# Moving VectorE's wait for the turned h1 rows, and three small instructions, behind the first product-key pick

## The chip, the cores and the metric

The kernel runs on the 8 cores of one Trainium2 chip. Each core computes 64 of the 512 tokens of one encoder layer. The metric is the device time of the slowest core, in microseconds (us). Each core has five engines with instruction streams of their own (TensorE or PE, VectorE or DVE, ScalarE or ACT, GpSimd or POOL, SyncE or SP), which wait for one another through semaphores, and 16 DMA engines.

## The reference, cut to what matters

After attention, Hyena and the second LayerNorm the layer ends with a product-key retrieval over 16384 experts of one neuron each:

```python
q = (hf @ wq).reshape(T, PEER_HEADS, PEER_QDIM)          # 8 heads
s1, s2 = scores of the two halves of q against 128 subkeys each
v1, i1 = lax.top_k(s1, 16); v2, i2 = lax.top_k(s2, 16)
sc, ci = lax.top_k(all 256 sums of v1 and v2, 16)
e = i1[ci // 16] * 128 + i2[ci % 16]                     # 16 experts of each head
g = softmax(sc)
a = einsum('tkd,td->tk', U[e], h)                        # 2048-long dot products
w = g * gelu(a)
out = einsum('tk,tkd->td', w, V[e])
h = LN(alpha * h + out)
```

For every token 8 x 16 = 128 rows of U and as many of V, 8 KB each, are fetched from HBM by index.

## The kernel before, in words

A core holds its 64 tokens twice on the 128 partitions, once for each of two heads, so the 8 heads are 4 groups g = 0 to 3, and a partition has 4 x 16 = 64 picks. One indirect DMA on GpSimd's queue fetches one row of 2048 floats for every partition (1 MB). There are 128 of them: n = 0 to 63 from U (`peer_u`), n = 64 to 127 from V (`peer_v`). They go round a ring of nine buffers (`expert_rows_x` twice, `expert_rows_2` and `_3`, `expert_rows_idft`, `wq_in_work`, and `expert_rows_w_out` three times).

Around the change the order is that in which the code is written, engine by engine.

- TensorE (`Routing.tensor`, L1617) makes the queries in four chunks. Chunk 0 (`first_chunk`, L1604 and L1605) is followed by its turn and the scores (L1639); then TensorE turns the new h1 back to rows (`SecondNorm.rows`, L1515 to L1522, 32 small matmuls in four quarters); then come chunks 1 to 3 (`chunk`, L1608, matmuls L1613), each with its scores. `routing.used` counts the chunks that are done.
- ScalarE (`Routing.scalar`) copies the scores of each chunk out of PSUM (L1659), which releases `pick` of that group. After the scores of chunk 0 it copies the four quarters of the h1 rows (`keep_rows`, L1528), each of which counts `h1_ready` up; 4 is all of them. Chunk 1 waits for the first of these.
- VectorE finishes the turned h1 (L1477, L1484). Before the change it then waits for `h1_ready` 4, and runs `set_halves` (L1902 to L1904: a constant, and two 128 x 128 matrices that the last norm's matmuls and the ScalarE function that is loaded ahead of it want at the very end). Then follow for each group `pick` (L1688 to L1717: two rounds of maximum, index and replace, the sums of candidates, and the indices) and a number of `dot` (L1825), 8, 16, 16 and 24 of them. A dot multiplies a fetched row by h1 and sums it; it reads the h1 rows. A pick reads only the scores.
- GpSimd issues the gathers in order (`gather`, L1788 to L1799). Gather 0 waits for the picks of group 0, gather 16 for those of group 1, and so on. Gather 5 waits for `routing.used` 2, the end of chunk 1, since the buffers from there on hold blocks of `peer_wq`. A gather from n = 9 on waits until VectorE has used the row nine before it.
- SyncE loads `peer_wq`: its last four blocks (1 MB each, `wq_in_w_out`) go out when chunk 0 is done.

Of the kernel before, what the change touches and what calls it, by code (L numbers as in the profile page):

```python
# [1958 lines left out]
def mixing_and_experts_stage(nc, at, a, v_tok, x1_tok, x2, mixT, gain, attn_halves, consts, dft, G, dft_landed,  # L1959
# [3 lines left out]
    with Scope(nc, 0, last=True) as s, ExitStack() as scopes:  # L1963

        def place(name):
            return scopes.enter_context(Scope(nc, at[name]))
# [19 lines left out]
        second = SecondNorm(s, mid, mixing, acc, x1, h1, hT, hT_split, consts)  # L1986
# [20 lines left out]
        experts = Experts(s, place("G"), small, ring, acc, h1, routing, consts)  # L2007
# [3 lines left out]
        @block.sync  # L2011
        def _(sp):
            def load_w_out(*ks):
                for k in ks:
                    sp.dma_start(w_out[k], a["w_out"][k]).then_inc(mixing.landed[k], 16)

            def load_wq(*ns):
                for n in ns:
                    sp.dma_start(wq[n], a["peer_wq"][n].rearrange("p (x c) -> p x c", x=4)).then_inc(routing.w_landed[n], 16)

            for m in (2, 3):
                convs.load_spectrum(sp, a["spectra"], m)
            sp.dma_start(idft[:, :, :], a["idft"]).then_inc(convs.idft_landed, 16)
            for m in range(4, 2 * LongConvs.NP):
                convs.load_spectrum(sp, a["spectra"], m)
                if m < 10:
                    load_w_out(m - 4)
                if m == 11:
                    load_wq(4)

            sp.wait_ge(convs.gated, 16)
            second.load_params(sp, a)
            load_w_out(6)

            sp.wait_ge(convs.u_ready, LongConvs.NP + 4)
            load_wq(8)

            sp.wait_ge(convs.u_ready, 2 * LongConvs.NP)
            load_w_out(7)
            load_wq(9)  # L2040

            sp.wait_ge(convs.multiplied, 2 * LongConvs.NP)
            load_wq(11)

            sp.wait_ge(mixing.back_ready, 2)
            load_wq(0, 1, 2, 3)
            routing.load(sp, a)

            sp.wait_ge(mixing.out_ready, 4)
            load_wq(5, 6, 7)  # L2050

            sp.wait_ge(second.turned, 4)
            load_wq(10)

            sp.wait_ge(routing.used, 1)
            load_wq(12, 13, 14, 15)

            sp.wait_ge(routing.used, Routing.NH)
            experts.load_params(sp, a)
            experts.store(sp, a["out"], stored)  # L2060
# [54 lines left out]
        @block.vector  # L2115
        def _(dve):
            link = Chain(dve, chain).link
            for kind, i in LongConvs.READS:
                (convs.multiply if kind == "piece" else convs.gate)(dve, i)
                if (kind, i) == ("piece", 12):  # L2120
                    mixing.norm.set_eps(dve)
                    second.norm.set_eps(dve, 1e-5 / ALPHA ** 2)
                    mixing.gate(dve, 0)
                if (kind, i) == ("piece", 13):
                    mixing.normalise(dve, link, 0)

            dve.wait_ge(convs.y_ready, 2 * LongConvs.NP - 1)
            convs.combine(dve, 2 * LongConvs.NP - 1)
            mixing.gate(dve, 1)
            mixing.normalise(dve, link, 1)  # L2130
            second.vector_first(dve, link, lambda q: q < 3 and routing.split_low(dve, q + 1))
            second.vector_second(dve)
            dve.wait_ge(second.h1_ready, 4)

            experts.set_halves(dve, link)
            dots = iter(range(PICKS))
            for g, n_dots in ((0, 8), (1, 16), (2, 16), (3, 24)):
                routing.pick(dve, link, g)
                for _ in range(n_dots):
                    experts.dot(dve, next(dots))  # L2140
            experts.split_last(dve, link)
            routing.normalise(dve, link)
            experts.accumulate(dve, link)
            experts.vector_norm(dve, link)
# [195 lines left out]
```

## Time and profile before

The runs shown have a median of 1050.39 us (1049.64 to 1050.79). The profiled execution took 1051.6 us.

| core | 0 | 1 | 2 | 3 | 4 | 5 | 6 | 7 |
|---|---|---|---|---|---|---|---|---|
| span in us | 1035.2 | 1040.7 | 1034.2 | 1041.7 | 1049.2 | 1042.7 | 1042.5 | 1050.1 |

| engine of core 7 | busy us | share of the span |
|---|---|---|
| PE | 634.7 | 60% |
| DVE | 689.2 | 66% |
| ACT | 246.8 | 24% |
| POOL | 400.6 | 38% |
| queue of GpSimd's gathers | 134.23 MB | 37.3% of 16 DMA engines |

A span is the time from a core's first instruction to its last. All times of a trace count from the start of the core's own span. TensorE's clock is shown as the part of full speed (2.4 GHz) that was granted, 1.00 or 0.50. The row "idle before, releaser" of an instruction tells how long its engine had nothing to do and which event let it go on. The DMA share is the mean busy share of the core's 16 DMA engines.

### The profile page before, as it was taken

To read this page: it belongs to the slowest core of one execution; us is meant where nothing else is said; L and a number is where in the kernel's file an instruction comes from. 1 tells how busy PE (TensorE), PEld (TensorE's weight loads), DVE (VectorE), ACT (ScalarE), POOL (GpSimd) and SP (SyncE) were. 2 spreads that over 40 slices of the span, in tenths; PEclk is the share of its full clock that TensorE was granted. 3 is DMA by queue.
4 is the path that set the end of the run, shared out by engine and by line. 5 is a ranking of instruction groups with operands and counts; after the bars stand their busy time and mean duration, and the time that the engine had idled before them with its cause. 6 is when DMAs were issued, how large, how long until landed. Compare 5 with 4: busy or idle time off the path is not lost.

```text
span 1050.1 us, 9238 instructions; the slowest of 8 cores (1034.2 to 1050.1 us)
## 1 busy us (share of the span) xinstructions
PE 634.7 (60%) x2646; PEld 459.2 (44%) x2646; DVE 689.2 (66%) x946; ACT 246.8 (24%) x384; POOL 400.6 (38%) x241
## 2 busy tenths in 40 slices
PE   2999979999999999899999998500000000000004
PEld 0666779888877777788863643100000000000001
DVE  5778745554454376386764625888989787777775
ACT  1567624443344354210012211210101010000000
POOL 2355440000000000065532007474858656777770
PEclk9999988999999999988899969855555555555556
DMA  8446246544533445385245447999999999999995
GB/s 234 107 137 192 102 160 215 173 146 149 158 123 124 157 151 165 136 291 219 73 157 214 164 161 245 318 350 346 334 336 338 339 339 340 344 333 340 344 338 192
DMA packets 49605, 238.51 MB, mean 227 GB/s; under 512 B 6409, under 2 KB 11849, under 8 KB 29588
## 3 DMA queue, kind: packets, MB, share of 16 engines
q0 software_dynamic: 18608, 134.23, 37.3%
q1 hardware_dynamic: 30948, 103.70, 30.6%
q8 instruction: 22, 0.36, 0.1%
q14 instruction: 27, 0.22, 0.1%
HBM read 227.95 MB, written 9.96 MB: 227 GB/s over the span
## 4 chain that ended last, share of the span: by engine, by line
DMA 25%; PE 15%; DVE 7%; issue 6%; POOL 5%; DVEq 0%; ACT 0%; POOLq 0%; ACTq 0%
DMA expert_rows_w_out<-peer_v,picks 7%; PE mixing_acc L1249 5%; DMA wq_in_work<-peer_v,picks 5%; DMA wq_in_work<-peer_u,picks 5%; DMA expert_rows_x<-peer_v,picks 5%; PE mixing_acc L1260 3%; PE mixing_acc L1413 2%; DMA expert_rows<-peer_u,picks 2%; DMA expert_rows_w_out<-peer_u,picks 2%; POOL expert_rows_w_out L1799 2%; DVE expert_sums L1856 1%; PE mixing_acc L1353 1%; POOL expert_rows L1799 1%; PE mixing_acc L1522 1%; POOL expert_rows_x L1799 1%
## 5 line engine op out<-in xcount | busy, mean ns | idle before, releaser
L244 PE MATMUL mixing_acc<-ones_sb 128*128 128x128 f32 x48 | 6.9, 304 | 351.0 <-DVE expert_sums L1856 351.0
L244 PEld LDWEIGHTS mixing_acc<-ones_sb 128*128 128x128 f32 x48 | 6.5, 214 | 351.8 <-issue 351.7
L1307 POOL TENSOR_TENSOR products<-products,imaginary_part 128x512 f32<-128x512 f32 x15 | 19.1, 1272 | 344.7 <-DVE products L1288 344.7
L887 PE MATMUL in_acc<-h0T_split,in_w_split 128*128 128x512 f32 (+1 forms) x320 | 123.3, 385 | 7.0 <-DVE in_w_split L146 3.7
L889 PE MATMUL in_acc<-h0T_split,in_w_split 128*128 128x512 f32 (+1 forms) x320 | 123.0, 384 | 0.0
L888 PE MATMUL in_acc<-h0T_split,in_w_split 128*128 128x512 f32 (+1 forms) x320 | 122.9, 384 | 0.0
L146 DVE TENSOR_TENSOR in_w_split<-raw_weights,in_w_split 128x1024 fp32r<-128x1024 f32 x86 | 101.8, 1221 | 32.1 <-ACT in_w_split L140 31.9
L140 ACT ACTIVATE in_w_split<-raw_weights 128x1024 fp32r<-128x1024 f32 x88 | 89.1, 1052 | 25.1 <-DMA raw_weights<-w_in 22.8
L887 PEld LDWEIGHTS in_acc<-h0T_split,in_w_split 128*128 128x128 f32 x320 | 63.1, 197 | 19.6 <-issue 8.7
L888 PEld LDWEIGHTS in_acc<-h0T_split,in_w_split 128*128 128x128 f32 x320 | 63.0, 197 | 10.4
L889 PEld LDWEIGHTS in_acc<-h0T_split,in_w_split 128*128 128x128 f32 x320 | 62.9, 197 | 10.3
L518 PE MATMUL filter_spectrum_acc<-taps_sum_difference,filter_dft 128*128 128x256 f32 x256 | 65.2, 404 | 3.6 <-DVE spectrum_piece L618 3.6
L1249 PE MATMUL mixing_acc<-v_tok,dft 128*128 128x256 f32 x256 | 65.1, 419 | 1.1 <-PEq L766 1.1
L1029 DVE TENSOR_TENSOR edges<-edge_taps,in_acc 128x7 f32<-128x7 f32 x16 | 2.6, 163 | 92.0 <-ACT conv L1120 92.0
L1249 PEld LDWEIGHTS mixing_acc<-v_tok,dft 128*128 128x128 f32 x256 | 54.0, 212 | 11.1 <-issue 2.1
L1856 DVE SCALAR_TENSOR_TENSOR expert_sums<-expert_rows_w_out,expert_weights,expert_sums 128x2048 f32<-128x2048 f32 x20 | 47.0, 2352 | 17.1 <-DMA expert_rows_w_out<-peer_v,picks 16.9
L1799 POOL DMA_INDIRECT expert_rows_w_out<-peer_v,picks x21 | 53.1, 2526 | 11.7 <-issue 4.9
L518 PEld LDWEIGHTS filter_spectrum_acc<-taps_sum_difference,filter_dft 128*128 128x128 f32 x256 | 49.2, 200 | 14.2 <-issue 7.9
L1825 DVE SCALAR_TENSOR_TENSOR expert_rows_w_out<-expert_rows_w_out,h 128x2048 f32<-128x2048 f32 x21 | 47.8, 2294 | 8.3 <-DMA expert_rows_w_out<-peer_u,picks 7.9
L1799 POOL DMA_INDIRECT expert_rows_w_out<-peer_u,picks x21 | 46.0, 2190 | 17.5 <-DVE picks L1717 10.0
L1799 POOL DMA_INDIRECT expert_rows_x<-peer_u,picks x15 | 24.8, 1652 | 64.4 <-DVE picks L1717 56.8
L1947 ACT ACTIVATE norm_std<-norm_meanvar,norm_eps 128x1 f32<-128x1 f32 x1 | 0.3, 295 | 196.8 <-DVE norm_meanvar L1926 196.8
(321 smaller groups left out, 1483.7 us busy)
## 6 DMA issues: line engine op xcount, KB each, us to landing
raw_weights<-w_in SPq DMA_DIRECT2D x88, 512.0 KB, 5.3
spectra<-spectrum_piece SPq DMA_DIRECT2D x16, 512.0 KB, 3.0
filter_spectrum<-spectra SPq DMA_DIRECT2D x16, 512.0 KB, 4.3
h<-x SPq DMA_DIRECT2D x4, 1024.0 KB, 12.7
w_out_rows<-w_out SPq DMA_DIRECT2D x4, 1024.0 KB, 7.5
wq_in_Y<-peer_wq SPq DMA_DIRECT2D x4, 1024.0 KB, 10.7
wq_in_w_out<-peer_wq SPq DMA_DIRECT2D x4, 1024.0 KB, 10.6
w_pairs<-f_w SPq DMA_DIRECT2D x8, 256.0 KB, 8.4
```

The costliest lines, as they stand in the source:

```text
L140: act.activation(self.part(i, 0), self.raw[:, i % RAW, :], ACT.Copy).then_inc(self.hi_ready, 1)
L146: engine.tensor_tensor(self.part(i, 1), self.raw[:, i % RAW, :], self.part(i, 0).bitcast(F32), ALU.subtract).then_inc(self.lo_ready[i % 2], 1)
L518: mm = pe.matmul(piece_ps[:, i % 2, par, part * UNIT:(part + 1) * UNIT], dft[:, 2 * par + x, at:at + P], sums[:, u % 2, part, 2 * par + x, :],
L887: pe.matmul(out, hi, xs[:, 0, k, 0:cols], start=k == 0, stop=False)
L888: pe.matmul(out, hi, xs[:, 1, k, 0:cols], start=False, stop=False)
L889: mm = pe.matmul(out, lo, xs[:, 0, k, 0:cols], start=False, stop=k == KC - 1)
L1249: mm = pe.matmul(out[:, q, :], self.dft[:, 2 * par + x, part * 2 * P + j * P:part * 2 * P + (j + 1) * P], self.z_tok[:, 2 * par + x, self. ...
L1260: mm = pe.matmul(out[:, b, :], self.idft[:, f, b * P:(b + 1) * P], self.Y[:, c, f % 2, f // 2, b // 2, :], start=f == 0, stop=f == 3)
L1413: return pe.matmul(self.out(q), self.mix[:, k, :, :].rearrange("p h t -> p (h t)"), self.w[k][:, q * 512:(q + 1) * 512], start=False, stop ...
L1799: pool.indirect_dma_start(self.place(n)[:, :], None, table, bass.IndirectOffsetOnAxis(self.routing.picks[:, k:k + 1], 0)).then_inc(self.la ...
L1825: dve.scalar_tensor_tensor(row, row, 1.0, self.h1[:, :], ALU.mult, ALU.mult, accum_out=self.dots[:, n:n + 1]).then_inc(self.used, 1)
L1856: dve.scalar_tensor_tensor(sums, self.place(n)[:, :], self.weights[:, n - PICKS:n - PICKS + 1], sums, ALU.mult, ALU.add).then_inc(self.use ...
```

## The change

The wait for the h1 rows leaves its place ahead of the picks and goes ahead of the first dot. The three instructions of `set_halves` go with it, behind the picks of group 0 and ahead of the wait.

```diff
             second.vector_second(dve)
-            dve.wait_ge(second.h1_ready, 4)
-
-            experts.set_halves(dve, link)
+
             dots = iter(range(PICKS))
             for g, n_dots in ((0, 8), (1, 16), (2, 16), (3, 24)):
                 routing.pick(dve, link, g)
+                if g == 0:
+                    experts.set_halves(dve, link)
+                    dve.wait_ge(second.h1_ready, 4)
                 for _ in range(n_dots):
                     experts.dot(dve, next(dots))
```

The first place is on VectorE, where the turned h1 is done and the picks of group 0 begin. Semaphores are used again in later stages and shown here under the name of the first use: `norm0_hi_ready` is the one that ScalarE raises when the scores are copied.

```order
 L1477 TENSOR_SCALAR h_turned<-mixing_acc,norm_cols 128x64 x3
 L1484 TENSOR_TENSOR h_turned_split<-h_turned,h_turned_split 128x4x64 [waits h1_turned_hi_ready] x2
-L1902 MEMSET norm_eps 128x1 [waits h1_ready]
-L1903 TENSOR_SCALAR half_fold<-fold_sb 128x128
-L1904 TENSOR_TENSOR half_apart<-ident_sb,half_fold 128x128 [waits x_landed2]
 L1674 MAX best<-key_scores 128x8 [waits norm0_hi_ready]
 L1674 MAX best<-key_scores 128x8
```

The first pick instruction now follows the last of the turned h1 and waits only for the scores.

The second place is on VectorE too, where the picks of group 0 end and the dots begin; `norm0_scale_ready` is raised by the picks themselves, `norm0_std_ready` by the landing of row 0.

```order
 L1716 TENSOR_REDUCE picked_rows<-same 128x32 [waits x_landed2]
 L1717 SCALAR_TENSOR_TENSOR picks<-picked_rows 128x16 [waits x_landed2]
-L1825 SCALAR_TENSOR_TENSOR expert_rows_x_4098,expert_dots<-expert_rows_x_4098,h_4061 128x2048 [waits norm0_scale_ready,norm0_std_ready]
+L1902 MEMSET norm_eps 128x1 [waits norm0_scale_ready]
+L1903 TENSOR_SCALAR half_fold<-fold_sb 128x128
+L1904 TENSOR_TENSOR half_apart<-ident_sb,half_fold 128x128 [waits x_landed2]
+L1825 SCALAR_TENSOR_TENSOR expert_rows_x_4098,expert_dots<-expert_rows_x_4098,h_4061 128x2048 [waits h1_ready,norm0_std_ready]
```

The three instructions stand between the picks and the first dot, and the first dot waits for the h1 rows and for its fetched row. On the other engines the order is the same.

## Rows read from the trace of the kernel before

**Rows 1.** The spans of three cores, with their mean granted TensorE clock.

```profile
core 4: 1049.2 us, clock 0.785
...
core 6: 1042.5 us, clock 0.790
...
core 7: 1050.1 us, clock 0.786
```

**Rows 2.** Busy time by stretch on core 7; the first line names the columns.

```profile
core 7: us, PE busy (x) PEld busy (x) DVE busy (x) ACT busy (x) POOL busy (x), PEclk, DMA share, GB/s
615.00:620.00 5.00, 5.00 (x16) 2.23 (x17) 0.00 (x0) 0.60 (x1) 0.00 (x0) 0.50 0.19 82
...
625.00:630.00 5.00, 5.00 (x13) 1.51 (x11) 4.17 (x20) 0.00 (x0) 0.00 (x0) 1.00 0.00 0
...
640.00:650.00 10.00, 10.00 (x25) 3.21 (x24) 6.94 (x6) 0.00 (x0) 8.47 (x6) 1.00 1.00 340
...
700.00:800.00 100.00, 0.00 (x0) 0.00 (x0) 88.00 (x137) 6.36 (x10) 63.95 (x33) 0.50 0.99 337
```

**Rows 3.** Timeline of core 7, VectorE: start, duration, instruction, idle before and its releaser.

```profile
622.28 0.06 DVE L1902 MEMSET norm_eps<- 128x1 f32 x1 [23.84 <-ACT h L1528]
...
623.17 0.48 DVE L1674 MAX8 best<-key_scores 128x8 f32<-128x128 f32 x2
...
632.87 0.17 DVE L1717 SCALAR_TENSOR_TENSOR picks<-picked_rows 128x16 uint32<-128x16 f32 x1
...
640.87 2.29 DVE L1825 SCALAR_TENSOR_TENSOR expert_rows_x<-expert_rows_x,h 128x2048 f32<-128x2048 f32 x1 [7.82 <-DMA expert_rows_x<-peer_u,picks]
...
657.00 2.36 DVE L1825 SCALAR_TENSOR_TENSOR wq_in_work<-wq_in_work,h 128x2048 f32<-128x2048 f32 x1 [1.03 <-DMA wq_in_work<-peer_u,picks]
```

**Rows 4.** Timeline of core 7, ScalarE.

```profile
605.98 0.38 ACT L1659 ACTIVATE key_scores<-mixing_acc 128x256 f32<-128x256 f32 x1 [0.91 <-PE mixing_acc L1639]
...
621.55 0.60 ACT L1528 ACTIVATE h<-mixing_acc 128x512 f32<-128x512 f32 x1 [3.29 <-PE mixing_acc L1522]
...
638.50 0.38 ACT L1659 ACTIVATE key_scores<-mixing_acc 128x256 f32<-128x256 f32 x1 [0.91 <-PE mixing_acc L1639]
```

**Rows 5.** Timeline of core 7, GpSimd, three of the gathers it issues.

```profile
633.97 1.11 POOL L1799 DMA_INDIRECT expert_rows_x<-peer_u,picks  x1 [56.82 <-DVE picks L1717]
...
640.18 0.94 POOL L1799 DMA_INDIRECT wq_in_work<-peer_u,picks  x1 [0.27 <-issue]
...
641.39 2.58 POOL L1799 DMA_INDIRECT expert_rows_w_out<-peer_u,picks  x1 [0.27 <-issue]
```

**Rows 6.** Timeline of core 7, TensorE, the last blocks of query chunk 1.

```profile
632.15 3.60 PE L1613 MATMUL mixing_acc<-w_out_rows_dft,h_turned 128*64 128x512 f32 x8
```

**Rows 7.** Timeline of core 4, VectorE.

```profile
621.28 0.06 DVE L1902 MEMSET norm_eps<- 128x1 f32 x1 [17.80 <-ACT h L1528]
...
640.22 2.29 DVE L1825 SCALAR_TENSOR_TENSOR expert_rows_x<-expert_rows_x,h 128x2048 f32<-128x2048 f32 x1 [8.17 <-DMA expert_rows_x<-peer_u,picks]
...
656.25 2.29 DVE L1825 SCALAR_TENSOR_TENSOR wq_in_work<-wq_in_work,h 128x2048 f32<-128x2048 f32 x1 [0.55 <-DMA wq_in_work<-peer_u,picks]
```

**Rows 8.** Timeline of core 4, ScalarE.

```profile
611.06 0.38 ACT L1659 ACTIVATE key_scores<-mixing_acc 128x256 f32<-128x256 f32 x1 [0.91 <-PE mixing_acc L1639]
...
620.55 0.60 ACT L1528 ACTIVATE h<-mixing_acc 128x512 f32<-128x512 f32 x1 [1.78 <-PE mixing_acc L1522]
```

**Rows 9.** Timeline of core 4, GpSimd, the first and the sixth gather.

```profile
632.98 1.11 POOL L1799 DMA_INDIRECT expert_rows_x<-peer_u,picks  x1 [50.65 <-DVE picks L1717]
...
639.36 0.94 POOL L1799 DMA_INDIRECT wq_in_work<-peer_u,picks  x1 [0.30 <-issue]
```

**Rows 10.** Timeline of core 4, TensorE, the last blocks of query chunk 1.

```profile
630.38 3.60 PE L1613 MATMUL mixing_acc<-w_out_rows_dft,h_turned 128*64 128x512 f32 x8
```

**Rows 11.** Busy time by stretch on core 6, in the columns of Rows 2.

```profile
635.00:640.00 5.00, 5.00 (x13) 1.64 (x12) 3.61 (x3) 0.00 (x0) 4.09 (x4) 1.00 1.01 424
...
700.00:800.00 100.00, 0.00 (x0) 0.00 (x0) 89.36 (x137) 6.37 (x10) 69.61 (x33) 0.50 0.99 339
```
## The prediction

> **What bounds the kernel now.** I read the views in this order: the spans of the cores, the busy time by stretch, and then the timelines of VectorE, ScalarE, GpSimd and TensorE around the change, on the two cores that end last. The spans [rows 1] say that cores 7 (1050.1) and 4 (1049.2) set the time; the others are 6 us or more below. The stretches of core 7 [rows 2] show two regimes. From 640 on the DMA engines are busy at a share of 0.99 to 1.00 and move 337 to 340 GB/s: the stream of 128 gathers, 134 MB, bounds the kernel to its end, and VectorE, 88% busy in 700 to 800, follows it. But between 615 and 635 the DMA engines do next to nothing (0.19, then 0.00). The stream is late, so I ask what starts it.
>
> Gather 0 is issued on core 7 at 633.97 and was released by VectorE's picks [rows 5], the last instruction of which runs at 632.87 [rows 3]. VectorE had stood idle for 23.84 us before L1902 at 622.28, released by ScalarE's last copy of h1 [rows 3], which runs from 621.55 to 622.15 [rows 4]. The scores, all that the picks need, were ready at 605.98 + 0.38 = 606.36 [rows 4]. So the wait for h1 stands on the path that sets the end, and for the picks it is needless. On core 4 the same idle time is 17.80 us [rows 7], because there the h1 rows came faster: the idle time ahead of its last copy is 1.78 us against 3.29 on core 7 [rows 4, 8], where the granted clock was 0.50 in 615 to 620 [rows 2].
>
> **The change part by part.**
>
> *The picks start earlier.* From ScalarE's end at 622.15 to L1902 at 622.28 a release takes 0.13. `set_halves` and its links take 623.17 - 622.28 = 0.89, and the picks 632.87 + 0.17 - 623.17 = 9.87 [rows 3]. Core 4: the picks began at 621.28 + 0.89 = 622.17 [rows 7]; they will begin at 611.06 + 0.38 + 0.13 = 611.57 [rows 8], which is 10.6 earlier. Core 7: 623.17 becomes 606.36 + 0.13 = 606.49, which is 16.7 earlier.
>
> *The gathers.* Gather 0 on core 4 moves from 632.98 [rows 9] to 622.4. Row 0 was ready for its dot at 640.22 [rows 7], 7.24 after the start of the issue, so it now lands at about 629.6. Rows follow each other by (656.25 - 640.22) / 5 = 3.21 [rows 7], so row 4 lands at 642.5. Gather 5 must wait for chunk 1, which ends at 630.38 + 3.60 = 633.98 [rows 10]; it went out at 639.36 [rows 9] and can now at 634.1. Row 5 needs its place in the queue at 642.5 + 3.2 = 645.7, and with a latency of 7.24 from 634.1 it could land at 641.3. The gate is 4.4 inside the limit, so the whole stream of core 4 moves by 10.6.
>
> Core 7: gather 0 moves from 633.97 to 617.3, row 0 from 640.87 to 624.2, and with a spacing of (657.00 - 640.87) / 5 = 3.23 row 4 lands at 637.1. Chunk 1 ends at 632.15 + 3.60 = 635.75 [rows 6]. Gather 5 is issued at 635.9 and row 5 lands 6.90 later, at 642.8, behind a gap of some 2.5 in which the queue is empty. It was at 657.00, so 14.2 is gained. A gather's issue took 0.94 while VectorE was free, and 2.58 at 641.39, while a dot ran [rows 5]; if that strikes gather 5, the gain is 12.6. I take 13.4.
>
> The Trainium skill, SBUF — State Buffer, "Who interferes with whom", says that GpSimd cannot write gather descriptors while VectorE holds the shared port pair, as it may in `tensor_scalar` copies in a two-port mode. By that rule `half_fold` would hold gather 0 back, since the change puts it just where gather 0 is issued. The sum by the page would be at most the 0.89 of `set_halves` more, by the rows nothing, because no row shows a gather beside that instruction.
>
> *`set_halves` and the wait in their new place.* Behind the moved instructions stand the first 8 dots and the picks of group 1. The dots need row 0, which is not there for 629.6 - 621.4 = 8.2 on core 4 and 624.2 - 616.4 = 7.8 on core 7; this covers the 0.89 us. Without the cover it would cost 0.89 once. The h1 rows are there at 620.55 + 0.60 = 621.15 on core 4 [rows 8] and 622.15 on core 7, ahead of row 0 on both, so the moved wait costs nothing. Those who want the result of `set_halves` want it some 400 us later.
>
> *The later gates.* The picks of group 1 follow dot 7. On core 7 row 7 lands no earlier than 642.8 + 2 x 3.2 = 649, and its scores are copied at 638.50 + 0.38 = 638.88 [rows 4]: 10 us in hand. A pick keeps VectorE from freeing buffers for 10 us, and 7 gathers of 3.2 us stand in the queue by then, as now.
>
> *The DMA side.* SyncE's last `peer_wq` blocks are nearly through in 615 to 620 on core 7 (82 GB/s [rows 2]), before row 0 moves. Nothing is added to the bytes. From row 0 to the end core 7 takes 1050.1 - 640.87 = 409.2 and core 4 1049.2 - 640.22 = 409.0: the remainder of a core is as good as fixed, wherever it starts. I count a shift of the stream as the same shift of the end.
>
> On core 6 the stream ran at 424 GB/s in 635 to 640 and at 339 in 700 to 800 [rows 11]. The Trainium skill, HBM Reference, "Specifications (TRN2)", says that two cores share a domain of HBM, and that one alone gets more than its share; the drop on core 6, once core 7's stream runs too, agrees. By that rule an earlier start is worth its full shift only where the partner moves as far. Where it didn't, the sum would lose a part of the difference between the two shifts, which is 3 us at most here.
>
> *The sum.* Core 4: 1049.2 - 10.6 = 1038.6. Core 7: 1050.1 - 13.4 = 1036.7. Core 4 becomes the last, with a span of 1038.6. The profiled execution took 1051.6 with a span of 1050.1, so 1.5 lie outside: 1040.1. The median of the runs is 1.2 below the profiled one (1050.39 to 1051.6): 1038.9. If the slowest core of an execution has its clock at 1.00 throughout, as core 4 had, before and after, it is 1050.4 - 10.6 = 1039.8. I take 1039.3 between the two. This case's own range goes from the shift of core 7's kind on the last core (1050.4 - 14.2 = 1036.2) to a loss of 1.6 at a gather's issue and 0.89 for `set_halves` (1039.8 + 2.5 = 1042.3).
>
> **The rivals.**
>
> *A part of the shift is lost on the way (1043.8).* The stream starts earlier, but the queue is empty again between row 4 and row 5 on every core, because the gate at gather 5 stays where it is. If only what the gate moves were gained, it would be 639.36 - 634.1 = 5.3 on core 4, and 1050.4 - 5.3 = 1045.1; with half of the rest kept, 1050.4 - 8.0 = 1042.4. The middle is 1043.8. For it: the gap on core 7 is real by my own times. Against it: on core 4, the one that decides, rows 0 to 4 still fill the queue for 8 us when gather 5 is let go.
>
> *All of it is gained (1035.0).* If the last core has slow h1 rows, as core 7, and row 5 lands sooner behind its gate than 6.90 later, it gains more than 14.2 and at most the 16.7 of its picks. The middle is 15.4: 1050.4 - 15.4 = 1035.0. Against it: the gate of chunk 1.
>
> *The gain is hidden anyway (1050.4).* If another chain set when the stream may run, say VectorE being the bound rather than DMA, nothing would move. It is idle for 1.03 before the dot of row 5 and waits for DMA there [rows 3], so I hold this to be unlikely.
>
> *Slower: chunk 1 is run at the low clock (1055).* VectorE, GpSimd and DMA now work beside the h1 rows and chunk 1. If the granted clock fell to 0.50 for it, each quarter of the h1 rows would take 3.29 - 1.78 = 1.5 longer, 6.0 in all, and chunk 1 (four times 3.60 for 8 blocks, 14.4) up to 14.4 longer. On core 4 gather 5 would go at 634.1 + 20.4 = 654.5 and row 5 land at 661.7, which is 5.5 later than 656.25: 1055.9. It decides from a delay of 656.25 - 7.24 - 634.1 = 14.9 us on. Against it: in 640 to 650 dots, gathers and a full DMA ran beside chunk 2 at a clock of 1.00, and the fall on core 7 came with VectorE and GpSimd at 0.00 [rows 2].
>
> **How the numbers follow.** Chances: the forecast 0.77, a part lost 0.11, all gained 0.06, hidden anyway 0.03, slower 0.03. The range of 8 in 10 or somewhat more takes in the forecast's own range and the nearer parts of the cases beside it: 1035.5 to 1043.5. This kernel's runs differ by about 0.2%, 2.1 us, so faster starts below 1048.3. Faster by over 0.2%: 0.77 + 0.11 + 0.06 = 0.94; within: 0.03; slower: 0.03.
>
> **What would show it.** VectorE's idle time before the picks of group 0 is 8 us rather than 24 on a core such as 7, and the releaser of MAX8 is ScalarE's L1659. L1902 to L1904 stand behind L1717. The first gather goes out 10 us or more earlier, while the h1 rows are still being copied or just after. Gather 5 is released by TensorE's L1613 and not by GpSimd's own issue. The hole in the DMA share in 615 to 635 is gone or down to a few us. From row 5 to the end it takes as long as before, about 393 us. The prediction is wrong if this last stretch has grown, if chunk 1 ends later than 636, or if the first dot is released by ScalarE's L1528 rather than by its row.

## The result, and the profile after

The changed kernel took 1040.97 us (median of 10 runs), where the kernel before took 1052.44 in the 10 runs beside it. The ratio is 0.9888 with a 95% interval of 0.9861 to 0.9915: 1.1% faster, and the whole interval lies below 1. Ratios here and below leave out executions in which the cores of a die ran longer at a lower clock. The profiled execution took 1043.5, 1.6 of them outside its span. Core 5, on which the prediction did not rest, now ends last:

```profile
core 4: 1037.6 us, clock 0.792
core 5: 1041.9 us, clock 0.783
...
core 7: 1030.8 us, clock 0.801
```

VectorE of core 4 after the change, in its timeline (start, duration, instruction, idle before it and what ended that):

```profile
611.90 0.49 DVE L1674 MAX8 best<-key_scores 128x8 f32<-128x128 f32 x2 [8.07 <-ACT key_scores L1659]
612.84 0.09 DVE L1677 MATCH_VALUE_LOAD best_i<-best,key_scores 128x8 f32 x1 [0.46 <-DVE best L1674]
...
621.96 0.18 DVE L1717 SCALAR_TENSOR_TENSOR picks<-picked_rows 128x16 uint32<-128x16 f32 x1
622.27 0.06 DVE L1902 MEMSET norm_eps<- 128x1 f32 x1
...
630.07 2.29 DVE L1825 SCALAR_TENSOR_TENSOR expert_rows_x<-expert_rows_x,h 128x2048 f32<-128x2048 f32 x1 [7.18 <-DMA expert_rows_x<-peer_u,picks]
...
645.34 2.29 DVE L1825 SCALAR_TENSOR_TENSOR wq_in_work<-wq_in_work,h 128x2048 f32<-128x2048 f32 x1 [0.16 <-DMA wq_in_work<-peer_u,picks]
```

Set these beside [rows 7]. The idle time has fallen from 17.80 to 8.07, and its releaser is now the copy of the scores. The first dot, which now carries the wait for h1, is released by its row and not by ScalarE. On GpSimd of the same core gather 0 goes out at 623.05 in place of 632.98 [rows 9], and there is a new wait ahead of gather 5, with TensorE's chunk 1 as its releaser:

```profile
623.05 1.11 POOL L1799 DMA_INDIRECT expert_rows_x<-peer_u,picks  x1 [41.06 <-DVE picks L1717]
...
628.21 0.94 POOL L1799 DMA_INDIRECT expert_rows_idft<-peer_u,picks  x1 [0.31 <-issue]
635.11 1.18 POOL L1799 DMA_INDIRECT wq_in_work<-peer_u,picks  x1 [5.96 <-PE mixing_acc L1613]
```

The wait costs core 4 nothing: row 5 is ready 10.2 after the issue, behind rows that were still under way. (On core 0, at clock 1.00 as well, the DMA share dipped to 0.39 for one microsecond, 626 to 627, and VectorE waited 2.38 for row 5.) On core 5 it does cost something. There the granted clock fell to 0.50 while h1 was turned back (it was so on core 7 before). Two of its gathers on GpSimd:

```profile
628.06 0.94 POOL L1799 DMA_INDIRECT expert_rows_idft<-peer_u,picks  x1 [0.27 <-issue]
641.53 0.94 POOL L1799 DMA_INDIRECT wq_in_work<-peer_u,picks  x1 [12.53 <-PE mixing_acc L1613]
```

The dots of rows 4 and 5 on its VectorE:

```profile
642.46 2.29 DVE L1825 SCALAR_TENSOR_TENSOR expert_rows_idft<-expert_rows_idft,h 128x2048 f32<-128x2048 f32 x1 [1.00 <-DMA expert_rows_idft<-peer_u,picks]
647.99 2.29 DVE L1825 SCALAR_TENSOR_TENSOR wq_in_work<-wq_in_work,h 128x2048 f32<-128x2048 f32 x1 [3.23 <-DMA wq_in_work<-peer_u,picks]
```

Two stretches of its time, in the columns of [rows 2]:

```profile
620.00:625.00 5.00, 5.00 (x17) 2.22 (x16) 2.34 (x8) 0.60 (x1) 1.68 (x2) 0.50 0.26 84
...
640.00:645.00 5.00, 3.44 (x19) 1.43 (x18) 3.76 (x4) 1.36 (x3) 3.20 (x2) 1.00 0.44 120
```

Gather 5 goes out when row 4 has all but landed; the DMA share falls to 0.44, and row 5 comes 5.5 after row 4 in place of 3.2.

The moved wait itself costs nothing on core 5 either, but by little: the last copy of h1 ends at 627.59, and row 0 is there for its dot at 629.34.

Since the stages ahead of this place end at other times on each core and in each execution (from 574 to 604 in the profiles here), spans of two executions differ by more than the change does. I therefore count on every core from the end of VectorE's last L1484, the instruction ahead of the change, and take means over the cores of a profile. "Low clock" are the cores on which the four quarters of h1 take 15 to 16 us after the scores, and not 10; "clock 1.00" are all others, and says nothing of the stages around the h1 rows. All numbers are differences of starts and ends in the timelines, the last column with the core's span as the end.

| kernel (profile) | cores | to dot 0 | to dot 5 | dot 5 to the end | to the end |
|---|---|---|---|---|---|
| before | 6, clock 1.00 | 36.0 | 51.0 | 393.6 | 444.6 |
| before | 2, low clock | 42.0 | 57.6 | 394.0 | 451.6 |
| after | 7, clock 1.00 | 26.1 | 41.1 | 393.5 | 434.6 |
| after | 1, low clock | 25.9 | 44.5 | 393.9 | 438.4 |

The gain is 10.0 us on a core at full clock and 13.2 on the one at low clock. It has all been made by dot 5. From there to the end the time is what it was.

### The profile page after: what moved, and what is told of

Same layout as the page of the kernel before. It is cut to its first block, busy times and chain, and to the rows that moved or that the text cites. A ratio compares the mean times of both kernels' runs of the same rounds, so it can differ in the third digit from the quotient of the medians.

```text
span 1041.9 us, 9238 instructions; the slowest of 8 cores (1023.1 to 1041.9 us)
## 1 busy us (share of the span) xinstructions
PE 641.9 (62%) x2646; PEld 463.2 (44%) x2646; DVE 690.5 (66%) x946; ACT 246.7 (24%) x384; POOL 404.5 (39%) x241
## 4 chain that ended last, share of the span: by engine, by line
DMA 23%; PE 17%; DVE 6%; issue 6%; POOL 4%; DVEq 0%; ACT 0%; POOLq 0%; ACTq 0%
DMA expert_rows_w_out<-peer_v,picks 12%; PE mixing_acc L1249 6%; DMA expert_rows_w_out<-peer_u,picks 5%; PE mixing_acc L1260 3%; DMA wq_in_work<-peer_u,picks 2%; DMA expert_rows_x<-peer_v,picks 2%; PE mixing_acc L1413 2%; DMA expert_rows<-peer_u,picks 2%; POOL expert_rows_w_out L1799 2%; PE mixing_acc L1613 1%; DVE expert_sums L1856 1%; PE mixing_acc L1353 1%; POOL expert_rows L1799 1%; PE mixing_acc L1522 1%; POOL expert_rows_x L1799 1%
## 5 line engine op out<-in xcount | busy, mean ns | idle before, releaser
L1799 POOL DMA_INDIRECT expert_rows_w_out<-peer_v,picks x21 | 45.3, 2157 | 21.7 <-DVE expert_sums L1856 16.0
L1799 POOL DMA_INDIRECT expert_rows_x<-peer_u,picks x15 | 30.5, 2034 | 46.9 <-DVE picks L1717 43.1
L1799 POOL DMA_INDIRECT expert_rows_w_out<-peer_u,picks x21 | 39.5, 1880 | 22.8 <-DVE expert_rows_w_out L1825 10.8
```

The costliest lines, as they stand in the source:

```text
L1799: pool.indirect_dma_start(self.place(n)[:, :], None, table, bass.IndirectOffsetOnAxis(self.routing.picks[:, k:k + 1], 0)).then_inc(self.la ...
```

## The experiments

Each was compared with the kernel before, in runs on the same chip. The edits are shown against the changed kernel. Line numbers in rows are those of the kernel they come from, up to five higher where lines were added. The first four stood beside each other on one chip, and so did the last four on another; the changed kernel itself was in the second set. The table of the profiles goes on here, and the sections below refer to it.

| kernel (profile) | cores | to dot 0 | to dot 5 | dot 5 to the end | to the end | ratio (95%) |
|---|---|---|---|---|---|---|
| wait alone | 6, clock 1.00 | 26.0 | 40.9 | 394.0 | 434.9 | 0.9863 (0.9824 to 0.9902) |
| wait alone | 2, low clock | 24.8 | 46.0 | 394.2 | 440.2 | |
| `set_halves` alone | 6, clock 1.00 | 35.3 | 51.0 | 394.2 | 445.1 | 0.9983 (0.9950 to 1.0015) |
| `set_halves` alone | 2, low clock | 41.4 | 57.7 | 395.4 | 453.2 | |
| half the wait | 6, clock 1.00 | 30.7 | 46.2 | 393.5 | 439.6 | 0.9925 (0.9895 to 0.9955) |
| half the wait | 2, low clock | 34.0 | 49.9 | 394.5 | 444.4 | |
| late gate | 5, clock 1.00 | 26.5 | 53.5 | 393.1 | 446.6 | 1.0022 (0.9993 to 1.0051) |
| late gate | 3, low clock | 25.1 | 61.5 | 394.3 | 455.9 | |
| changed, again | 5, clock 1.00 | 27.1 | 42.5 | 393.7 | 436.2 | 0.9869 (0.9834 to 0.9904) |
| changed, again | 3, low clock | 27.8 | 48.3 | 393.5 | 441.7 | |
| fine gates | 4, clock 1.00 | 26.9 | 42.5 | 394.7 | 437.3 | 0.9869 (0.9838 to 0.9900) |
| fine gates | 4, low clock | 27.4 | 43.2 | 394.6 | 437.8 | |
| fine gates, wait alone | 3, clock 1.00 | 26.8 | 41.4 | 393.1 | 434.6 | 0.9847 (0.9804 to 0.9890) |
| fine gates, wait alone | 5, low clock | 26.0 | 41.4 | 394.3 | 435.7 | |
| sixteen halves | 4, clock 1.00 | 27.0 | 41.8 | 392.7 | 434.5 | 0.9867 (0.9826 to 0.9908) |
| sixteen halves | 4, low clock | 28.0 | 47.4 | 392.5 | 439.9 | |

The two sets can't be laid side by side without care. In the second, most cores ran query chunk 0 at a granted clock of 0.81, a level between 0.50 and 1.00 (core 2 of the changed kernel again, in the columns of [rows 2]):

```profile
600.00:605.00 5.00, 5.00 (x20) 3.87 (x18) 0.00 (x0) 0.00 (x0) 0.00 (x0) 0.81 0.42 179
```

There the scores are copied 9.1 to 9.8 after the last L1484, where it is 7.9 to 8.4 in the profiles before and after, in the first set, and on four cores of "fine gates, wait alone". That makes the columns up to dot 0, dot 5 and the end some 1.2 us longer. Counted from the scores to the end at clock 1.00, the changed kernel takes 426.7 in its first profile and 426.9 in its second. The same count gives 425.2 for the kernel with sixteen halves, which only has more work to do, so differences of 2 us between two such means say nothing.

### Only the wait is moved

```diff
             second.vector_second(dve)
+            experts.set_halves(dve, link)
...
                 if g == 0:
-                    experts.set_halves(dve, link)
                     dve.wait_ge(second.h1_ready, 4)
```

> Only the wait is behind the picks; set_halves stands ahead of the picks and runs at once after the turned h1. Theory (the wait ahead of the picks held back the gather stream, and set_halves has cover in either place): picks of group 0 start when the scores are copied, as in the changed kernel; ratio to the kernel before 0.989, the same as the changed kernel within 0.002. Rival (the 0.89 us of set_halves behind the picks costs part of the gain): 0.1% faster than the changed kernel, 0.988. The picks took 10.24 us in the changed kernel and 9.87 before. If that comes from the first step of a chain of dependent instructions after a long idle time, they take 10.24 here too; if it comes from set_halves having stood ahead of them, they take 9.87.

The ratio is 0.9863, 0.0025 below that of the changed kernel in its first comparison and 0.0006 below that in its second (below); the interval holds both. The time to the end at full clock is the same, 434.9 against 434.6. Together with the next experiment this shows that the wait is the cause. The intervals are too wide for 0.1%, so the times don't tell whether `set_halves` has a price; the row to look at is the one of the picks. On core 7 of this kernel:

```profile
599.71 0.22 DVE L1903 TENSOR_SCALAR half_fold<-fold_sb 128x128 f32<-128x128 f32 x1
...
607.82 0.49 DVE L1674 MAX8 best<-key_scores 128x8 f32<-128x128 f32 x2 [7.49 <-ACT key_scores L1659]
...
617.52 0.18 DVE L1717 SCALAR_TENSOR_TENSOR picks<-picked_rows 128x16 uint32<-128x16 f32 x1
```

The picks took 9.88, not 10.24: the 0.46 of idle time behind the first MAX8 of the changed kernel is absent, although VectorE had been idle for 7.49 ahead of it. This goes against the idle time as its cause.

### Only `set_halves` is moved

```diff
             second.vector_second(dve)
+            dve.wait_ge(second.h1_ready, 4)
...
                 if g == 0:
                     experts.set_halves(dve, link)
-                    dve.wait_ge(second.h1_ready, 4)
```

> Only set_halves is moved behind the picks; the wait for all h1 rows stays ahead of them. Theory: the picks start 0.89 us earlier than before and 9.7 to 16 us later than in the changed kernel, so the time is the one before less 0.5 to 0.9 us: ratio 0.9993 (0.998 to 1.001). Rival (the gain came from set_halves, or from something else than the wait): ratio under 0.995.

On core 4, which had the low clock in this profile, the picks still wait for the last of h1:

```profile
614.59 0.49 DVE L1674 MAX8 best<-key_scores 128x8 f32<-128x128 f32 x2 [23.76 <-ACT h L1528]
```

The ratio is 0.9983, and its interval holds 1. Dot 0 comes 0.7 earlier, and by dot 5 nothing is left of it (51.0 and 51.0). The last instruction of these picks:

```profile
624.30 0.18 DVE L1717 SCALAR_TENSOR_TENSOR picks<-picked_rows 128x16 uint32<-128x16 f32 x1
```

So they took 9.89 with no `set_halves` ahead of them, and the second explanation of the 0.37 falls as well. What makes it is open.

### Half of the wait

```diff
             second.vector_second(dve)
+            dve.wait_ge(second.h1_ready, 2)
```

> The picks wait for two of the four quarters of h1; the rest is the changed kernel. A dose: on a core at clock 1.00 quarters come every 2.38 us, so the picks start 4.8 + 0.9 = 5.7 us earlier than before (7.8 + 0.9 = 8.7 on a core at 0.50). Theory (the end moves with the start of gather 0, one to one): 5.7 us off, ratio 0.9945, about half of the changed kernel's gain. Rival (the gain is capped by the gate of gather 5 and not by the start of gather 0): the gate is at the same place, gather 5 went out 5.3 us later than the gate before, so the full gain or at least 0.990.

The ratio of 0.9925 (0.9895 to 0.9955) holds the 0.9945 of the theory, but its lower end just touches the rival's 0.990. The profile decides. At full clock the time to the end is 439.6, 5.0 less than before and 5.0 more than after: half of the gain for about half of the wait. VectorE on core 4, the first pick and the dot of row 5:

```profile
609.34 0.49 DVE L1674 MAX8 best<-key_scores 128x8 f32<-128x128 f32 x2 [13.10 <-ACT h L1528]
...
642.84 2.29 DVE L1825 SCALAR_TENSOR_TENSOR wq_in_work<-wq_in_work,h 128x2048 f32<-128x2048 f32 x1 [0.29 <-DMA wq_in_work<-peer_u,picks]
```

Gather 5 on GpSimd of the same core:

```profile
627.52 2.95 POOL L1799 DMA_INDIRECT wq_in_work<-peer_u,picks  x1 [1.28 <-PE mixing_acc L1613]
```

Gather 5 goes out at its gate, but row 5 is used 15.3 later. Nothing waits for the gate here; the place in the queue decides, and that hangs on gather 0.

### The gate of gather 5 moved to the end of chunk 2

```diff
-            pool.wait_ge(self.routing.used, 2)
+            pool.wait_ge(self.routing.used, 3)
```

> The changed kernel, with gather 5 waiting for chunk 2 of the queries in place of chunk 1, which ends 16.4 us later. It is the rival of a late gate, made on purpose. Theory: gather 5 goes out at about 651 on a core at clock 1.00, row 5 lands 6.5 to 7.2 us later at 658, 12.7 later than in the changed kernel and 1 to 2 us later than before the change; the gathers of rows 0 to 4 gain nothing. Ratio 1.001 (0.999 to 1.004). Rival (the stream catches up afterwards, with two cores of a pair sharing what the other leaves): under 0.996.

This is the slower rival's mechanism, a gate that opens too late, with another cause for the lateness. Gather 5 on GpSimd of core 6, which had the low clock:

```profile
648.98 0.94 POOL L1799 DMA_INDIRECT wq_in_work<-peer_u,picks  x1 [29.16 <-PE mixing_acc L1613]
```

The dots of rows 4 and 5 on its VectorE:

```profile
631.39 2.29 DVE L1825 SCALAR_TENSOR_TENSOR expert_rows_idft<-expert_rows_idft,h 128x2048 f32<-128x2048 f32 x1 [0.93 <-DMA expert_rows_idft<-peer_u,picks]
656.21 2.29 DVE L1825 SCALAR_TENSOR_TENSOR wq_in_work<-wq_in_work,h 128x2048 f32<-128x2048 f32 x1 [22.52 <-DMA wq_in_work<-peer_u,picks]
```

Dot 0 is as early as in the changed kernel (26.5), dot 5 is 12.4 later, and the end 12.0 later. At full clock that is 2.0 behind the kernel before, as expected. The ratio is 1.0022, of which the interval leaves open whether it is slower than before or the same; all of the gain is gone in either case. From dot 5 to the end it takes 393.1, against 393.6 before: nothing to speak of is caught up.

### The changed kernel again

> The changed kernel once more, beside the three others of this comparison. Ratio to the kernel before 0.9888 (0.986 to 0.992). No theory differs on it.

Ratio 0.9869, in the range. It is the measure for the next three.

### A gate for each of gathers 5 to 7

```diff
             for x in range(4):
                 mm = pe.matmul(...)
+            if g == 1 and j < 3:
+                mm.then_inc(self.block_used, 1)
...
-        elif n == self.AFTER_WQ:
+        elif self.AFTER_WQ <= n < self.AFTER_WQ + 3:
+            pool.wait_ge(self.routing.block_used, n - self.AFTER_WQ + 1)
+        elif n == self.AFTER_WQ + 3:
             pool.wait_ge(self.routing.used, 2)
```

> The changed kernel, with gathers 5, 6 and 7 waiting each for the one block of chunk 1 that stands in their buffer, and only gather 8 for the end of chunk 1. Theory: on a core at clock 1.00 nothing, since rows 0 to 4 fill the queue until after the old gate; on a core at 0.50 the hole between rows 4 and 5 (3.23 us of idle time on the slow core of the changed kernel, against 1.0 in a full queue) goes. So on the slow core 2 to 3 us, and in the median, where a slow core is last in about half of the executions, 0 to 2 us: ratio 0.9875 (0.985 to 0.990). Rival (the gate costs nothing anywhere, because the partner core uses the hole and gives it back): ratio as the changed kernel beside it, within 0.0005, and on a slow core the time from row 0 to the end stays 412 to 416 where others have 408 to 410; theory says 408 to 411 on all.

Core 5 had the low clock again. Gather 5 on its GpSimd:

```profile
629.07 1.98 POOL L1804 DMA_INDIRECT wq_in_work<-peer_u,picks  x1 [2.47 <-PE mixing_acc L1614]
```

The stretch in which the changed kernel had its hole, in the columns of [rows 2]:

```profile
640.00:645.00 5.00, 4.41 (x18) 1.81 (x19) 3.30 (x5) 0.77 (x2) 4.46 (x3) 1.00 0.99 329
```

The hole is closed. From dot 0 to the end the four low-clock cores take 409.8 to 411.0 (the theory said 408 to 411); with the old gate those of this set took 410.9 to 415.1. The table's means make the gain look too large (dot 5 at 43.2 against 48.3, the end 3.9 earlier), because two of the three low-clock cores of the changed kernel beside it also ran chunk 1 at a granted clock of 0.81, which made their gate later still. The third, core 5, is like those of the fine gates: its dot 5 stood at 47.6 and its end at 439.9 (the four of the sixteen halves, with the old gate too, have 47.4 and 439.9). Against it the fine gates bring dot 5 forward by 4.4 and the end by 2.1, the low end of the theory's 2 to 3. The 2.1 alone would be no more than such means differ by; the closed hole and dot 5 are what shows it.

The other half of the expectation failed: the ratio of the two is the same, 0.9869. Each interval is 0.3% wide to either side, some 3 us, so a gain of 2 us on some of the cores can't be seen in them. At full clock the cores ended at 437.3 where they were at 436.2. The rival's reason for it, that a partner gains from a hole and now no longer does, isn't borne out: in the kernel with only the wait moved the partners of the two cores with holes ended at 435.3 in the mean, and the four others at 434.7.

### The fine gates with only the wait behind the picks

The edits are those of the two kernels "only the wait is moved" and "a gate for each", together.

> The finer gates, and only the wait behind the picks (set_halves stays ahead of them). Theory: the picks take 9.87 as they did with the wait alone behind them, in place of 10.24, so 0.4 us faster than the finer gates alone: ratio 0.987 (0.983 to 0.990), the fastest or as fast as any. Rival (0.37 us of the picks is nothing): the same as the finer gates alone. The interval will hardly tell these two apart; the start of gather 0 after the scores will.

VectorE of core 5:

```profile
610.65 0.49 DVE L1677 MAX8 best<-key_scores 128x8 f32<-128x128 f32 x2 [8.74 <-ACT key_scores L1662]
611.25 0.09 DVE L1680 MATCH_VALUE_LOAD best_i<-best,key_scores 128x8 f32 x1
...
620.36 0.18 DVE L1720 SCALAR_TENSOR_TENSOR picks<-picked_rows 128x16 uint32<-128x16 f32 x1
```

The ratio of 0.9847 is the lowest of all, and its interval (0.9804 to 0.9890) holds that of every version with the whole wait moved. The picks took 9.87 to 9.90 on all cores, as expected, and gather 0 went out that much sooner after the scores. I can't say from these runs that it beats the changed kernel. In the table it looks better than it is, since four of its cores had their scores 1.2 us earlier than the others of this set.

### Sixteen times `half_fold`

```diff
-        link(dve.tensor_scalar(self.half_fold[:, :], fold[:, :], 0.5, None, ALU.mult))
+        for _ in range(16):
+            link(dve.tensor_scalar(self.half_fold[:, :], fold[:, :], 0.5, None, ALU.mult))
```

> The changed kernel with the multiplication that makes half_fold done sixteen times, each linked to the next, where gather 0 is issued: some 5 us of VectorE work more. Theory (cover): row 0 lands 7 us after the picks, so nothing is lost; the first dot starts at most 0 to 1 us later, ratio within 0.001 of the changed kernel. Rival (the port: GpSimd can't write its descriptors beside this instruction): the issues of gathers 0 to 3 take longer than the 1.11 and 0.94 us that they took, up to 2.5, and row 0 lands 1 to 4 us later; ratio up to 0.992.

VectorE of core 4:

```profile
619.87 5.69 DVE L1904 TENSOR_SCALAR half_fold<-fold_sb 128x128 f32<-128x128 f32 x16
...
627.99 2.29 DVE L1825 SCALAR_TENSOR_TENSOR expert_rows_x<-expert_rows_x,h 128x2048 f32<-128x2048 f32 x1 [2.03 <-DMA expert_rows_x<-peer_u,picks]
```

The first two gathers on its GpSimd:

```profile
620.66 1.11 POOL L1799 DMA_INDIRECT expert_rows_x<-peer_u,picks  x1 [45.34 <-DVE picks L1717]
622.07 0.95 POOL L1799 DMA_INDIRECT expert_rows_x<-peer_u,picks  x1 [0.30 <-issue]
```

Five gathers were issued in this time at 1.11, 0.95, 0.95, 0.93 and 0.95, the times that they have beside an idle VectorE. The dot still waits for its row, now for 2.03. The ratio is 0.9867 beside 0.9869. So the cover of some 7 us is real, and the instruction doesn't hold the gathers' issue back, not even sixteen times.

## Why the prediction was right, and where it was off

**The time.** 1039.3 was forecast, in a range from 1035.5 to 1043.5, and 1040.97 was measured, 1.1% less than the kernel before beside it. The forecast was 11.1 below the 1050.4 it started from; the kernel before took 2 us more beside the changed one (1052.44), and the measured difference is 11.5.

**The picks start at the scores: right.** VectorE was idle for 8.07, the releaser is L1659. The moves of the wait alone and of `set_halves` alone show that it is the wait, and about half the wait gives half the gain.

**The length of the picks: missed by 0.37.** I took 9.87 from the kernel before; they took 10.24. The extra is one pause of 0.46 behind the first pair of MAX8. In the kernel before the same pause stood inside `set_halves`, behind `half_fold` (core 4):

```profile
621.97 0.29 DVE L1904 TENSOR_TENSOR half_apart<-ident_sb,half_fold 128x128 f32<-128x128 f32 x1 [0.46 <-DVE half_fold L1903]
```

So in the sum the 0.89 of `set_halves` held the pause, and the picks did not. Two explanations were tried and both fell.

**The shift of the stream, 10.6 on a core at full clock: right, at 10.0.** 0.37 of the difference are the picks.

**The gate of gather 5: right in kind, its release mis-sized.** I had 0.1 to 0.15 between the end of chunk 1 and the issue of gather 5. It took 0.78 on core 4 (634.33 to 635.11) and 0.77 on core 5, nearly as long as from the picks to gather 0 (0.9). On core 4 that was inside the 4.4 of slack. On the low-clock core the issue took 0.94, as in the better of my two cases, and row 5 was used 7.2 after the chunk's end, where I had 7.05. The gain there is 13.2; I took 13.4.

**Which core ends last: the step of the sum that failed.** I had core 4's kind last, at full clock, since core 7 would gain more and fall behind it. In the profiled execution the last core was one at low clock, 5, and in the second set it was so in all four profiles. Core 5 was also as late as core 4 in the stages ahead (its last L1484 ended at 603.48, that of core 7 before at 598.44). With that start and my 13.4 my own sum would have given it 603.5 + 451.6 - 13.4 = 1041.7; it ended at 1041.9. A low-clock core gains 3 us more than the others but still needs 3.8 more to the end (438.4 against 434.6), and which cores get the low clock changes from one execution to the next. My sum carried the clock and the start of each core in one profile over into another execution. The error was small, because the two cases lie 1 to 3 us apart; that the number held in spite of it is in part luck.

**A sign that came up.** I had written that the prediction is wrong if chunk 1 ends later than 636. On core 5 it ended at 637.16 + 3.60 = 640.76:

```profile
637.16 3.60 PE L1613 MATMUL mixing_acc<-w_out_rows_dft,h_turned 128*64 128x512 f32 x8
```

Counted from the last L1484 that is 37.3, as on core 7 before (635.75 - 598.44). Chunk 1 had not become slower; the sign was set as a time of the span, and those move by more than this from one execution to the next. It should have been set from L1484.

**`set_halves` and the moved wait at no cost: right**, and shown with sixteen times the work. The rule on the shared port that I weighed, from the Trainium skill, SBUF — State Buffer, "Who interferes with whom", would have made the issues longer in that kernel, had the instruction run in a two-port mode. They were not. Which mode the instruction ran in the rows don't show.

**The rest of the stream takes the same time: right.** Dot 5 to the end is 392.5 to 395.4 in the means of all ten profiles.

**The partner of a pair: seen, in a direction that I had not counted.** While core 5's queue had its hole, core 4 ran faster:

```profile
core 4: us, PE busy (x) PEld busy (x) DVE busy (x) ACT busy (x) POOL busy (x), PEclk, DMA share, GB/s
...
640.00:650.00 10.00, 10.00 (x24) 3.15 (x23) 9.01 (x7) 0.00 (x0) 8.66 (x5) 1.00 0.98 406
700.00:800.00 100.00, 0.00 (x0) 0.00 (x0) 89.17 (x139) 6.36 (x10) 69.60 (x33) 0.50 1.00 341
```

406 GB/s, where the two cores run at 341 and 338 later. This agrees with the rule of the Trainium skill, HBM Reference, "Specifications (TRN2)", that a core alone gets more than its share. In the rates it is seen; that it brings a core's end forward no mean here shows. Row 5 of core 4 came at 645.34; with its stages 0.36 later than before I had it at 646.1.

**The rivals.** "A part is lost": the wide gap was on the low-clock core alone, as the numbers had said; of the seven others one, core 0, had the dip of a microsecond. "Hidden anyway" fell with the time. "Slower by a low clock in chunk 1": the granted clock stayed 1.00 on core 4 all through chunk 1 and was back at 1.00 on core 5 from 630 on, with dots and gathers beside it, so its cause did not come up in this profile. It did, in part, in others. From the end of the last copy of h1 to ScalarE's copy of chunk 1's result it is 13.0 at clock 1.00. On core 5 of the changed kernel in its second profile the 0.50 reached into chunk 1, and it is 15.0; on cores 0 and 1 chunk 1 ran at 0.81 for the most part, and it is 17.0 and 16.3. Core 0, in the columns of [rows 2]:

```profile
605.00:610.00 5.00, 5.00 (x11) 1.57 (x10) 4.67 (x5) 0.00 (x0) 0.00 (x0) 0.81 1.02 429
```

The earlier start isn't what does it, since with `set_halves` alone moved core 5 has 15.0 as well. Gather 5 of cores 0 and 1 went out 42.4 after the last L1484 where it is 32.4 on core 2, a delay of 10.0 with that of the h1 rows in it, and below the 14.9 from which it would eat the whole gain. The rival's mechanism, a late gate, is real. The late gate opened 16.4 later than the present one and ended 2.0 behind the kernel before; I had put the point from which it decides at 14.9, which gives 1.5, or 2.1 with the 0.6 that the release takes longer than I had it.

## What to carry to other kernels

When a resource runs full to the end of the program, ask what starts it, and check for each wait ahead of that start whether the instructions right behind it need what is waited for. A wait belongs ahead of the first instruction that reads the data, and independent work goes ahead of it. When a start is moved, look for the next gate of the same stream, and work out how much of what is already under way covers it: here five gathers covered 16 us, and a gate that opened 16.4 us later took the whole gain back. Compare profiles from a point in the program right ahead of the change, and by the clock that a core was granted, since spans of two executions differ by as much as such a change.

## What the runs showed of the hardware that I had not expected

- A core at low clock while it turns back the h1 rows is nothing rare: 1 to 5 of 8 cores in every profile, and not the same ones. Four quarters then take 15 to 16 us in place of 10.
- The granted clock has a level between 0.50 and 1.00: in the second set most cores ran chunk 0 at 0.81, and two cores chunk 1.
- The issue of a gather takes up to 3.06 us while dots run on VectorE (core 6 of "fine gates, wait alone"), but 0.93 to 0.95 (1.11 for the first) beside sixteen linked multiplications of 128 x 128 by a constant. What the dots do that these don't isn't shown.
- A pause of 0.46 us stands behind the first of the linked instructions in the picks, in the changed kernel, the one with the late gate, that with the fine gates, and that with sixteen halves; it is absent where `set_halves` was ahead of the picks or where a wait for h1 stood there by itself. A second pause of 0.46 stands ahead of L1717 in the picks of group 1 on every core of eight of the ten profiles, and is absent there in the two kernels that have an additional wait or fifteen additional multiplications ahead. So it isn't bound to the first linked instruction after a long idle time, and may hang on the place in VectorE's stream. Its cause is open.
